# The last stage takes the expert rows into its tiles by adding DMA transfers from GpSimd's queue instead of by VectorE

**Profiler page.** How to read it: one execution, slowest core, us unless ns; L and a number is a source line. 1 busy time by engine, 2 the same in 40 slices (tenths; PEclk the granted TensorE clock), 3 DMA queues, 4 the chain that set the end, 5 groups by cost and what they waited for, 6 DMA issues and landing times. The chain is left out here.

```text
span 3765.0 us, 54540 instructions
## 1 busy us (share of the span) xinstructions
PE 3388.6 (90%) x20117; PEld 3045.1 (81%) x20118; DVE 1671.9 (44%) x1720; ACT 1293.5 (34%) x1655; POOL 724.9 (19%) x623
## 2 busy tenths in 40 slices
PE   4999999999999887969999919999999999999970
PEld 4999999999999864649999917778888787778750
DVE  4112112100111146860101148568888858747566
ACT  4000000000000034750101117557878757646552
POOL 0222223222222111222222121101111111101110
PEclk8999999999999998999999959999999999999985
DMA  3111111212222281214323249669999969958677
GB/s 137 57 52 57 64 57 52 70 65 76 83 83 63 96 320 60 66 63 168 113 80 111 82 131 349 245 251 343 357 370 358 371 245 365 370 202 299 239 298 305
DMA packets 364966, 675.01 MB, mean 179 GB/s; under 512 B 33658, under 2 KB 206458, under 8 KB 354255
## 3 DMA queue, kind: packets, MB, share of 16 engines
q1 hardware_dynamic: 305540, 569.13, 42.4%
q10 hardware_dynamic: 46443, 66.14, 4.8%
q0 software_dynamic: 12896, 38.52, 2.8%
HBM read 620.47 MB, written 97.28 MB: 191 GB/s over the span
## 5 line engine op out<-in xcount | busy, mean ns | idle before, releaser
L1929 DVE TENSOR_TENSOR e_w_lo<-expert_raw,e_w_hi 128x2048 fp32r<-128x2048 f32 x388 | 874.2, 2288 | 282.7 <-ACT e_w_hi L1852 272.6
L1852 ACT ACTIVATE e_w_hi<-expert_raw 128x2048 fp32r<-128x2048 f32 x388 | 744.7, 1920 | 306.2 <-PE e_gu L1771 255.1
L266 PE MATMUL p_z<-hT_hi,p_w_hi 128*128 128x384 f32 x2304 | 771.9, 335 | 9.8 <-POOL p_w_lo L254 9.8
L267 PE MATMUL p_z<-hT_lo,p_w_hi 128*128 128x384 f32 x2304 | 770.6, 334 | 0.0
L268 PE MATMUL p_z<-hT_hi,p_w_lo 128*128 128x384 f32 x2304 | 770.4, 334 | 0.0
L266 PEld LDWEIGHTS p_z<-hT_hi,p_w_hi 128*128 128x128 f32 x2304 | 433.2, 188 | 9.9 <-issue 9.9
L267 PEld LDWEIGHTS p_z<-hT_lo,p_w_hi 128*128 128x128 f32 x2304 | 433.2, 188 | 0.0
L268 PEld LDWEIGHTS p_z<-hT_hi,p_w_lo 128*128 128x128 f32 x2304 | 433.1, 188 | 0.0
L1771 PE MATMUL e_gu<-e_w_hi,e_xT_hi 128*128 128x512 f32 x1216 | 390.7, 392 | 9.4 <-issue 7.6
L1771 PE MATMUL e_gu<-e_w_lo,e_xT_hi 128*128 128x512 f32 x1216 | 387.8, 390 | 0.0
L1771 PE MATMUL e_gu<-e_w_hi,e_xT_lo 128*128 128x512 f32 x1216 | 387.5, 390 | 0.0
(11 more groups left out here) (282 smaller groups left out, 4796.9 us busy)
## 6 DMA issues: line engine op xcount, KB each, us to landing
expert_raw<-w_ei SPq DMA_DIRECT2D x256, 1024.0 KB, 8.4
expert_raw<-w_eo SPq DMA_DIRECT2D x128, 1024.0 KB, 10.4
p_w_raw<-w_in SPq DMA_DIRECT2D x96, 512.0 KB, 3.8
f_r<-expert_rows SPq DMA_DIRECT2D x18, 1024.0 KB, 26.1
d_k<-cache_k SPq DMA_DIRECT2D x8, 2048.0 KB, 13.9
d_v<-cache_v SPq DMA_DIRECT2D x8, 2048.0 KB, 8.3
m_w_raw<-w_out SPq DMA_DIRECT2D x32, 512.0 KB, 3.5
n_x<-x SPq DMA_DIRECT2D x9, 1024.0 KB, 4.9
```

The lines of the kernel that those rows point to most:

```text
L266: pe.matmul(out, w_hi[:, k, :], x_hi[:, xk, cols], start=(k == 0), stop=False)
L267: pe.matmul(out, w_hi[:, k, :], x_lo[:, xk, cols], start=False, stop=False)
L1852: act.activation(w_hi[:, s, :], raw[:, r, :], ACT.Copy).then_inc(hi_done, 1)
L1929: dve.tensor_tensor(w_lo[:, s, :], raw[:, r, :], w_hi[:, s, :], ALU.subtract).then_inc(lo_done[r], 1)
```

**Old kernel.**

| | us |
|---|---|
| median of 3 runs | 3766.56 (3764.18 to 3768.77) |
| the profiled execution: its own time | 3766.73 |
| the profiled execution: its span in the trace | 3765.0 |
| busy over the whole span: PE, DVE, ACT, POOL | 3388.6, 1671.9, 1293.5, 724.9 |

**Reference program.**

```python
x = x + mixer(rms_norm(x))                       # x1 of the kernel, 1152 x 2048
y = zeros.at[tok_s].add(ys * w_s)                # two expert rows for each token
x = x + y
out = x * rsqrt(mean(x * x) + 1e-6) * norm_final
```

**Modification.** Both expert rows of a tile are added straight into the tile of `x1` in SBUF by two DMA transfers of 1 MB with an adding operation, issued by GpSimd. The second transfer of a tile waits until the first has landed; it is issued after the first one of the tile four places on. The buffers for loaded expert rows are gone, and with their space the scaled result gets nine tiles of its own. VectorE keeps the mean, the reciprocal and the scaling. ScalarE's squares wait for the second added row, and write what isn't used into PSUM. The stores, and the loads of the weights and of two tiles, go through SyncE's queue.

```diff
--- before.py
+++ after.py
@@ -1983,19 +1983,19 @@
 def phase_final(c, early):
 
     nc, io, sem = c.nc, c.io, c.sem
-    DEEP = 7
     HD = D // 2
     NE = len(early)
+    LEAD = 4
     with ExitStack() as mem:
         def sb(name, shape, dt=F32):
             return mem.enter_context(nc.sbuf_tensor(name, shape, dt))
 
-        r0, r1 = (sb(f"f_{n}", [P, DEEP, D]) for n in ("r0", "r1"))
-        late = sb("f_x", [P, NT - NE, D])
-        g, junk = sb("f_g", [P, D]), sb("f_junk", [P, 2, HD])
+        late, y = sb("f_x", [P, NT - NE, D]), sb("f_y", [P, NT, D])
+        g = sb("f_g", [P, D])
         parts, rstd = sb("f_parts", [P, NT, 2]), sb("f_rstd", [P, NT])
-        rows_loaded, x_loaded = c.sems("f_rows_loaded", DEEP), c.sems("f_x_loaded", NT - NE)
-        g_loaded, paired, summed, stored = sem("f_g_loaded"), sem("f_paired"), sem("f_summed"), sem("f_stored")
+        junk = mem.enter_context(nc.psum_tensor("f_junk", [P, 2, HD], F32))
+        x_loaded, first_added, both_added = c.sems("f_x_loaded", NT - NE), c.sems("f_first_added", NT), c.sems("f_both_added", NT)
+        g_loaded, stored = sem("f_g_loaded"), sem("f_stored")
         squared, mean_ready, root_done, rstd_done, ready = (sem(f"f_{n}") for n in (
             "squared", "mean_ready", "root_done", "rstd_done", "ready"))
 
@@ -2007,67 +2007,54 @@
 
         with nc.Block() as block:
 
+            @block.gpsimd
+            def _(pool):
+                def add(t, n, done):
+                    pool.dma_start(x_tile(t), io.expert_rows[n * TOK + t * P:n * TOK + (t + 1) * P, :], accum_op=ALU.add).then_inc(done[t], 16)
+
+                for t in range(NT + LEAD):
+                    if t < NT:
+                        if t >= NE:
+                            pool.wait_ge(x_loaded[t - NE], 16)
+                        add(t, 0, first_added)
+                    if t >= LEAD:
+                        pool.wait_ge(first_added[t - LEAD], 16)
+                        add(t - LEAD, 1, both_added)
+
             @block.sync
             def _(sp):
+                sp.dma_start(g[:], io.norm_final.to_broadcast([P, D])).then_inc(g_loaded, 16)
+                for n in range(NT - NE):
+                    sp.dma_start(late[:, n, :], io.x1[(n + NE) * P:(n + NE + 1) * P, :]).then_inc(x_loaded[n], 16)
                 for t in range(NT):
-                    s = t % DEEP
-                    if t >= DEEP:
-                        sp.wait_ge(paired, 2 * (t - DEEP) + 2)
-                    sp.dma_start(r0[:, s, :], io.expert_rows[t * P:(t + 1) * P, :]).then_inc(rows_loaded[s], 16)
-                    if t >= DEEP:
-                        sp.wait_ge(summed, 2 * (t - DEEP) + 2)
-                    sp.dma_start(r1[:, s, :], io.expert_rows[t * P + TOK:(t + 1) * P + TOK, :]).then_inc(rows_loaded[s], 16)
-                    if t == 0:
-                        sp.dma_start(g[:], io.norm_final.to_broadcast([P, D])).then_inc(g_loaded, 16)
-                    if t >= NE - 2 and t + 2 < NT:
-                        sp.dma_start(late[:, t + 2 - NE, :], io.x1[(t + 2) * P:(t + 3) * P, :]).then_inc(x_loaded[t + 2 - NE], 16)
+                    sp.wait_ge(ready, 2 * t + 2)
+                    sp.dma_start(io.y_all[t * P:(t + 1) * P, :], y[:, t, :]).then_inc(stored, 16)
+                sp.wait_ge(stored, 16 * NT)
 
             @block.vector
             def _(dve):
-                def add(t):
-                    s = t % DEEP
-                    dve.wait_ge(rows_loaded[s], 32 * (t // DEEP + 1))
-                    for b in range(2):
-                        dve.tensor_tensor(half(r1[:, s, :], b), half(r0[:, s, :], b), half(r1[:, s, :], b), ALU.add).then_inc(paired, 1)
-                    if t >= NE:
-                        dve.wait_ge(x_loaded[t - NE], 16)
-                    for b in range(2):
-                        dve.wait_ge(paired, 2 * t + b + 1)
-                        dve.tensor_tensor(half(x_tile(t), b), half(x_tile(t), b), half(r1[:, s, :], b), ALU.add).then_inc(summed, 1)
-
-                def scale(t):
+                dve.wait_ge(g_loaded, 16)
+                for t in range(NT):
+                    dve.wait_ge(squared, 2 * t + 2)
+                    dve.tensor_tensor(parts[:, t, 0:1], parts[:, t, 0:1], parts[:, t, 1:2], ALU.add).then_inc(mean_ready, 1)
                     dve.wait_ge(root_done, t + 1)
                     dve.reciprocal(rstd[:, t:t + 1], parts[:, t, 0:1]).then_inc(rstd_done, 1)
                     dve.wait_ge(rstd_done, t + 1)
+                    dve.wait_ge(both_added[t], 16)
                     for b in range(2):
-                        dve.scalar_tensor_tensor(half(x_tile(t), b), half(x_tile(t), b), rstd[:, t:t + 1], half(g[:], b), ALU.mult,
+                        dve.scalar_tensor_tensor(half(y[:, t, :], b), half(x_tile(t), b), rstd[:, t:t + 1], half(g[:], b), ALU.mult,
                                                  ALU.mult).then_inc(ready, 1)
-
-                def mean(t):
-                    dve.wait_ge(squared, 2 * t + 2)
-                    dve.tensor_tensor(parts[:, t, 0:1], parts[:, t, 0:1], parts[:, t, 1:2], ALU.add).then_inc(mean_ready, 1)
-
-                add(0)
-                dve.wait_ge(g_loaded, 16)
-                for t in range(NT):
-                    mean(t)
-                    if t + 1 < NT:
-                        add(t + 1)
-                    scale(t)
 
             @block.scalar
             def _(act):
                 for t in range(NT):
+                    act.wait_ge(both_added[t], 16)
                     for b in range(2):
-                        act.wait_ge(summed, 2 * t + b + 1)
                         if t > 0:
                             act.wait_ge(squared, 2 * t + b - 1)
                         act.activation(junk[:, b, :], half(x_tile(t), b), ACT.Square, accum_out=parts[:, t, b:b + 1]).then_inc(squared, 1)
                     act.wait_ge(mean_ready, t + 1)
                     act.activation(parts[:, t, 0:1], parts[:, t, 0:1], ACT.Sqrt, bias=c.eps[:], scale=1.0 / D).then_inc(root_done, 1)
-                    act.wait_ge(ready, 2 * t + 2)
-                    act.dma_start(io.y_all[t * P:(t + 1) * P, :], x_tile(t)).then_inc(stored, 16)
-                act.wait_ge(stored, 16 * NT)
```

**Forecast.** With the adds' chain gone, DMA transfers were to bound the last stage: 3662.73 + 118.9 + 9.75 gives 3791.4, and with 1.7 us from span to time and some start-up 3794 us, 0.7% slower, between 3749 and 3838.

**Outcome.** Change in run time: +0.53%.

| | us |
|---|---|
| before, median of 5 runs | 3764.64 (3759.68 to 3768.77) |
| changed, median of 5 runs | 3785.07 (3780.40 to 3787.90) |
| ratio, with its 95% interval | 1.0053 (1.0038 to 1.0067) |
| span of the profiled execution, before and changed | 3765.0 and 3782.9 |

The changed kernel is 20 us slower, by medians. The last stage, from its first issue to the end of the span, took 3765.0 - 3662.73 = 102.3 us before and takes 3782.9 - 3658.26 = 124.6 us now, 22.4 us more by unrounded numbers. It begins 4.5 us earlier in this execution; the stages ahead of it have the same instructions as before.

A forecast was written before the change was run, and what follows sets the result against it.

The forecast's parts named there:

- The chain of two adds, scaling, store issue and squares: Last stage before the change: these steps, one after another, bound each tile at 9.98 us, the adds taking 4.54 us.
- An adding transfer costs two plain ones: Last stage's DMA transfers: an adding one was estimated at 5.06 us, a plain one at 2.53 us.
- 18 adding, three loads and eight stores: Changed last stage: these transfers of 1 MB each were to take 118.9 us, ahead of the exposed last store.
- a tail of 9.75 us: End of the last stage: 5.45 us from first square to last store's issue, then 4.3 us to the end.
- The stage starts at 3662.73 us: Start of the last stage, taken from the profile before and used as the base of the forecast sum.
- Strongest other side: Last stage: adding costs no more than a plain transfer, 29 x 2.53 us plus tail, about 3749 us; chance 0.25.
- The other side, up to 3839 us: Last stage: adding slower than half rate or GpSimd's queue starving beside stores; three times a plain transfer gives 3839 us.

**Why the prediction was right.**

The main cause: an adding transfer of 1 MB into SBUF holds the DMA engines 5.06 us, a plain one of the same size from the same queue 2.51 us. The stage has 18 adding ones, which is 18 x 2.55 = 45.9 us more than with plain ones, and it is bound by the DMA engines: their busy share is 1.02 up to the last tile's squares. With both transfers of every tile made plain (the expert rows then aren't added), and nothing else altered, the kernel took 3738.98 us. So the adding itself costs 46 us (3785.07 - 3738.98), while the rest of the change earns only 26 us (3765.05 - 3738.98); the difference is the measured loss of 20 us. How the 26 us divide between taking VectorE's adds off the chain, moving the stores to SyncE's queue and giving the scaled result tiles of its own, no run here shows.

1. *The chain of two adds, scaling, store issue and squares bounds the stage before, with the transfers not far behind.* Right. A tile followed the last after 9.98 us, and with that chain gone and all transfers plain the stage fell from 102.3 to 77.1 us, its engines full. In the changed kernel that chain is gone: VectorE is busy for 22.43 of the 115 us up to the last square, and the chain of waits consists of transfers.
2. *An adding transfer costs two plain ones, 5.06 us.* This was an estimate, which no row had shown, and it was right: 5.06 us from the busy share of GpSimd's queue (71.1% of 128 us, 18 transfers). That share reads some 2% high (it came to 1.02 where 1 is full), and by bytes it is 4.95 us, so the agreement to the last digit is luck; the factor of two isn't. Three altered kernels bear on it. With half of the transfers adding, the stage took 99.4 us, between 77.1 us for none and 124.6 us for all. With each adding transfer replaced by two plain ones it took 126.1 us. And the plain transfers alone showed that the queue isn't to blame, as they moved at 416 to 424 GB/s.
3. *18 adding, three loads and eight stores come to 118.9 us before the last tile's squares, with a tail of 9.75 us.* The tail was right, 9.66 us (3782.9 - 3773.24). The sum before it was 3.9 us too high: it took 115.0 us. Only the last store was to fall into the tail, but the store before it was issued at 3771.26 us, 2 us before the last tile's squares, and the tail moved 2.4 MB (248 GB/s over 9.66 us), which is 2.3 transfers. The 1.3 transfers too many in the sum are worth 3.3 us at 2.53 us each.
4. *The stage starts at 3662.73 us.* In the profiled execution it started at 3658.26, 4.5 us sooner. The stages ahead have the same instructions, and in the altered kernels the start lay between 3655.50 and 3664.26, so I take it for scatter of executions and no effect of the change, though no run tests that. The sum (3.9 us) and the start (4.5 us) together make up most of the 9 us between the 3794 us forecast and the 3785.07 us measured, and the second of them has nothing to do with the mechanism.
5. *Strongest other side: an adding transfer costs no more than a plain one, and the time is 3749 us.* The condition isn't met: an adding transfer costs two. The direction of the price was right and its size 10 us off, since with plain transfers the kernel took 3739 us: the stage started 7 us earlier than was assumed (3655.50 us), and reached the last tile's squares after 67.4 us, where 29 plain transfers were to take 73.4. The other side, up to 3839 us for an adding transfer at three times a plain one or a queue that starves beside the stores, didn't come either: 5.06 us is two times, not three.

The Trainium skill, page "Collectives: The Full Stack", section "The bandwidth ceiling: the fold count and why AG ≠ RS ≠ AR", explains that a reduction in the DMA engines runs at about half of a copy's rate because it reads two sources. That is told of traffic between cores; the rate into SBUF here agrees with it, 212 GB/s beside 416 and 5.06 us beside 2.51. That the second read is the reason, and not the adder, no run here shows: the run with two plain transfers shows only that the engines' time is the same.

The order of the adds costs nothing: issued one place behind the first instead of four, the second adds let the first squares start 15 us sooner, and the kernel took 3786.38 us beside 3785.07.

**What to carry to other kernels.**

An add moved from a compute engine into a DMA transfer isn't free: count each adding transfer as two plain ones (shown here for 1 MB of f32 from DRAM into SBUF), and compare the sum with what the engines had to spare. Here the time of 18 more transfers was put on engines that were already full in the middle of the stage before (0.99) and 0.74 busy over all of it. From this one would expect such a change to pay where the DMA engines have time to spare and the adding engine bounds the stage; no run here shows such a case. With nine of the 18 transfers adding and nine plain, which leaves part of the adding out, the kernel took 3759.95 us beside 3765.05, so that half of the adding already used up 21 of the 26 us that the rest of the change earns. And look at the busy share beside GB/s: bytes alone would have shown the changed stage as half loaded.

**What the runs showed of the hardware.**

- The records of an adding transfer count no more packets and bytes than those of a plain one: 18 of them are 2592 packets and 18.88 MB, as 18 plain ones are, at twice the busy time.
- GpSimd's own time to issue an adding transfer of 128 rows was 0.86 to 2.3 us, median 0.92 for twelve of them; for a plain one it was 0.54 us. GpSimd was busy for 16 us of the stage up to the last tile's squares and didn't bound it.
- A plain transfer of 1 MB from GpSimd's queue held the engines no longer than one from SyncE's (nine stores and three loads): 2.51 us beside 2.54 us (0.226 x 135 / 12) in the kernel without adding.
